# Sample attention slots: turning and multiplying the probabilities in pairs of blocks, and moving the pooled turns behind the last value products

## The edit

In slots 2 to 7 the turns of the probabilities are issued in pairs (0 and 1, 2 and 3, 4 and 5), and so are the products with the values; each pair of products follows some other work. `turn_pooled` now follows the products of blocks 4 and 5 instead of standing ahead of the product of block 5. The table of turns and ACT's copies follow the new order. SP's, POOL's and DVE's lists are as before.

```diff
-                     ("p", k, 0), ("p", k, 1), ("window", m, 0), ("p", k, 2), ("u", turned_before(t, 2), 0), ("keys", f, 2),
-                     ("o", o, 0), ("o", o, 1), ("p", k, 3), ("y", y, 0), ("y", y, 1), ("p", k, 4), ("y", y, 2), ("u", turned_before(t, 3), 0), ("keys", f, 3),
-                     ("y", y, 3), ("p", k, 5), ("u", NU - 1 if t == 1 else None, 0), ("pooled", f, 0), ("y", y, 4), ("y", y, 5))
+                     ("p", k, 0), ("p", k, 1), ("window", m, 0), ("u", turned_before(t, 2), 0), ("keys", f, 2),
+                     ("o", o, 0), ("o", o, 1), ("p", k, 2), ("p", k, 3), ("y", y, 0), ("y", y, 1), ("y", y, 2), ("u", turned_before(t, 3), 0), ("keys", f, 3),
+                     ("y", y, 3), ("p", k, 4), ("p", k, 5), ("u", NU - 1 if t == 1 else None, 0), ("pooled", f, 0), ("y", y, 4), ("y", y, 5))
...
                         turn_p(k, 0)
                         turn_p(k, 1)
-                        times_v(k, 0)
                     if m is not None:
                         turn_recent(m)
                     scores(f, 1)
                     if m is not None:
                         turn_pc(m)
                     if k is not None:
-                        turn_p(k, 2)
+                        times_v(k, 0)
                         times_v(k, 1)
...
                     if k is not None:
+                        turn_p(k, 2)
                         turn_p(k, 3)
-                        times_v(k, 2)
                     if with_y:
                         turn_y(0)
                     scores(f, 2)
...
                     if k is not None:
-                        turn_p(k, 4)
+                        times_v(k, 2)
                         times_v(k, 3)
                     if with_y:
                         turn_y(2)
...
                     if k is not None:
+                        turn_p(k, 4)
                         turn_p(k, 5)
-                        times_v(k, 4)
                     scores(f, 3)
                     if t == 1:
                         turn_unit(NU - 1)
+                    if k is not None:
+                        times_v(k, 4)
+                        times_v(k, 5)
                     turn_pooled(f)
                     if with_y:
                         turn_y(4)
-                    if k is not None:
-                        times_v(k, 5)
...
-                    if k is not None:
-                        copy_p(k, 2)
                     copy_ahead(t, 2)
                     copy_keys(f, 2)
...
                     if k is not None:
+                        copy_p(k, 2)
                         copy_p(k, 3)
                     if with_y:
                         gelu_y(0)
                         gelu_y(1)
-                    if k is not None:
-                        copy_p(k, 4)
-                    if with_y:
                         gelu_y(2)
...
                         gelu_y(3)
                         round_tile(act, job_glu, 0, 0)
                     if k is not None:
+                        copy_p(k, 4)
                         copy_p(k, 5)
```

## What the kernel has to compute

```
s2 = einsum('bqgnd,bgqksd->bgnqks', qg, kg) * scale - slopes * dsel      # scores of the selected blocks
p2 = softmax(s2)
o_s = einsum('bgnqks,bgqksd->bqgnd', p2, vg)                             # probabilities times values
o_w = window attention over the last 512 positions, same form
```

## The kernel as it stood

| | |
|---|---|
| median of 3 runs | 2070.92 us (2070.55 to 2072.81) |
| the profiled execution | 2067.7 us |
| its span, first to last instruction | 2065.9 us |
| PE busy | 2000.7 us, 97% of the span |
| DVE, ACT, POOL busy | 51%, 39%, 6% |
| granted clock of TensorE over the span | 0.993 of full speed |

### Profiler output for the unedited kernel

The page is one execution under the profiler, slowest core; times in us unless marked ns, Lnnn a source line. Parts: engine busy times, 40 slices in busy tenths (PEclk is TensorE's granted clock), DMA queues, the critical chain, the costliest instruction groups (busy, mean ns, idle before and its releaser), DMA issues.

```text
span 2065.9 us, 38827 instructions
## 1 busy us (share of the span) xinstructions
PE 2000.7 (97%) x15876; PEld 1889.8 (91%) x15876; DVE 1062.6 (51%) x1664; ACT 802.7 (39%) x1141; POOL 133.8 (6%) x215
## 2 busy tenths in 40 slices
PE   7999999998989999999999999999999999999997
PEld 7999988988876666999999999999999999999997
DVE  5444586874655555556544444444444444444443
ACT  5232333342446667544334333233323333233344
POOL 1033000021011111000010000000000000000011
PEclk9999999999999999999999999999999999999999
DMA  7755544666377998466555445655556545555543
GB/s 192 206 156 163 137 118 124 165 143 185 96 299 281 361 379 286 127 188 228 143 151 149 147 142 159 180 149 151 161 141 182 157 142 159 174 155 150 162 129 119
DMA packets 556660, 363.42 MB, mean 176 GB/s; under 512 B 69906, under 2 KB 535267, under 8 KB 555715
## 3 DMA queue, kind: packets, MB, share of 16 engines
q1 hardware_dynamic: 475810, 312.95, 49.5%
q10 hardware_dynamic: 76912, 39.66, 7.2%
q0 software_dynamic: 3824, 9.30, 1.5%
HBM read 344.14 MB, written 22.32 MB: 177 GB/s over the span
## 4 chain that ended last, share of the span: by engine, by line
PE 63%; issue 3%; DVE 2%; DMA 1%; ACT 1%; SPq 0%; POOL 0%; POOLq 0%; ACTq 0%; DVEq 0%
PE bank L276 57%; PE bank L1969 1%; PE bank L1891 1%; PE bank L1900 1%; DMA arena<-in_cache_kv_dram 1%; PE bank L2007 1%; DVE w_lo L252 1%; PE bank L1978 0%; ACT w_hi L247 0%; PE bank L1922 0%; DMA w_raw<-in_w_gate_dram 0%; PE bank L1940 0%; PE bank L2237 0%; DMA actF<-y_scratch 0%; PE bank L2053 0%
## 5 line engine op out<-in xcount | busy, mean ns | idle before, releaser
L276 PE MATMUL bank<-hx,w_hi 128*128 128x320 f32 x3072 | 676.5, 309 | 2.2 <-DVE w_lo L252 2.1
L252 DVE TENSOR_TENSOR w_lo<-w_raw,w_hi 128x2048 fp32r<-128x2048 f32 (+2 forms) x222 | 464.0, 2090 | 342.7 <-ACT w_hi L247 342.6
L276 PE MATMUL bank<-act,w_hi 128*128 128x320 f32 x2432 | 537.0, 310 | 3.2 <-DVE w_lo L252 2.4
L276 PEld LDWEIGHTS bank<-hx,w_hi 128*128 128x128 f32 x3072 | 513.7, 188 | 3.2 <-issue 3.0
L247 ACT CAST w_hi<-w_raw 128x2048 fp32r<-128x2048 f32 (+2 forms) x222 | 385.8, 1738 | 317.1 <-PE bank L276 301.3
L276 PE MATMUL bank<-hx,w_lo 128*128 128x320 f32 x1536 | 474.6, 309 | 0.0
L276 PEld LDWEIGHTS bank<-act,w_hi 128*128 128x128 f32 x2432 | 406.1, 188 | 4.7 <-DVE w_lo L252 3.1
L276 PE MATMUL bank<-act,w_lo 128*128 128x320 f32 x1216 | 375.7, 309 | 0.0
L276 PEld LDWEIGHTS bank<-hx,w_lo 128*128 128x128 f32 x1536 | 288.3, 188 | 0.0
L730 PE MATMUL bank<-actr,half_hi 128*128 128x320 f32 x1024 | 230.6, 313 | 5.5 <-DVE half_lo L699 5.4
L276 PEld LDWEIGHTS bank<-act,w_lo 128*128 128x128 f32 x1216 | 228.3, 188 | 0.0
(11 more groups left out here) (415 smaller groups left out, 1720.4 us busy)
## 6 DMA issues: line engine op xcount, KB each, us to landing
arena<-in_cache_kv_dram SPq DMA_DIRECT2D x120, 512.0 KB, 6.6
w_raw<-in_w_gate_dram SPq DMA_DIRECT2D x44, 1024.0 KB, 5.2
w_raw<-in_w_up_dram SPq DMA_DIRECT2D x44, 1024.0 KB, 5.2
w_raw<-in_w_down_dram SPq DMA_DIRECT2D x64, 704.0 KB, 4.5
half_raw<-in_w_in_dram ACTq DMA_DIRECT2D x61, 512.0 KB, 4.0
w_raw<-in_w_in_dram SPq DMA_DIRECT2D x20, 1024.0 KB, 5.1
w_raw<-in_w_glu_dram SPq DMA_DIRECT2D x32, 512.0 KB, 5.0
w_raw<-in_w_out_dram SPq DMA_DIRECT2D x16, 1024.0 KB, 5.7
```

The costliest lines, as they stand in the source:

```text
L252: nc.vector.tensor_tensor(w_lo[s][:, 0:job.kt * job.width], raw[s][:, 0:job.kt * job.width], w_hi[s][:, 0:job.kt * job.width].bitcast(F32) ...
L276: mm = pe.matmul(bank[:, 0:NT], w[s][:, at:at + P], x[:, kk, :], start=first and k == 0 and m == 0, stop=final and k == job.kt - 1 and m == 2)
```

## A guess before measuring

PE, busy nearly everywhere, was taken as the bound, with slot 7 a relay across engines. 0 (slots) + 5.6 (relay) + 1.8 (clock) = +7.4 us on the median of 2070.92 gives 2078.3 us, range 2073.0 to 2083.0.

## Measured

Change in run time: +0.49%.

| | before | after |
|---|---|---|
| median, both timed together (6 runs each) | 2070.64 us | 2079.64 us (2078.01 to 2083.09) |
| ratio | | 1.0049, 95% interval 1.0039 to 1.0059 |
| the profiled execution | 2067.7 us | 2083.09 us |
| its span | 2065.9 us | 2081.3 us |
| PE busy | 2000.7 us | 2010.3 us |

The changed kernel is slower by 8 to 12 us; the forecast was 2078.3 us, in a range from 2073.0 to 2083.0.

The account below looks back on a forecast made before the run.

Parts of the forecast that it names:

- Slots 2 to 6, 0 us: Slots 2 to 6: PE's 0.24 us wait for ACT's copy only changes its line; all waits together gain 0.
- the 0.32: Each slot: pooled turns' 0.32 us wait for DVE's copy goes, but the 0.36 product no longer covers ACT's gelu.
- The bound by DVE: Slots 2 to 6: POOL's copies slow L2672 by 0.53 us; taken as 0, at most 2.7 us loss over five slots.
- late pages: Rival: page loads issued 2.24 us later make PE wait in slots 3 to 6; +4, 2082 us; chance 0.08.
- Step 1: Slot 7: the product of block 0 moves 2.24 us later, behind window turns, a score and the compressed turn.
- Step 2: Slot 7: POOL's copy and y's loads follow block 0's product; PE's wait for y grows from 0.69 to 3.6 us.
- Step 3: Slot 7: block 2's product comes after y's first turn, 5.82 us later; the first w_glu tile's load moves with it.
- Step 4: Slot 7: ACT's rounding waits for the tile, copies of blocks 4 and 5 behind it; PE waits some 3 us.
- The relay's 5.6 us: Slot 7: chain of value product, POOL copy, SP load and PE costs 5.6 us, landings giving 5.0 to 6.0.
- The clock, 1.8 us: Slot 7: new PE waits bring one stretch at 1.2 GHz; 1.8 us taken, between 0 and some 4.5.
- short landings: Rival, slot 7: loads of y and the tile land sooner, relay costs some 3.5 us; 2074.4 us; chance 0.12.
- the pairs pay: Rival: six slots lose their 0.24 and 0.32 us waits, -3.4, slot 7 costs nothing; 2067.5 us; chance 0.07.

Follow-up runs that it names:

- e1: Kernel before with the change in slots 2 to 6 only, slot 7 in the old order; ratio to before 1.0014 (1.0004-1.0025).
- e2: Kernel before with the change in slot 7 only, slots 2 to 6 in the old order; ratio to before 1.0027 (1.0017-1.0038).
- e6: Changed kernel, but only half the columns of the last sample's pages are loaded; ratio to before 1.0040 (1.0022-1.0058).
- e12: Changed kernel with 24 extra constant turns ahead of y's first turn and 40 ahead of block 4's product in slot 7; 2079.29 us.
- e9: Changed kernel with block 0's product back in every slot; in slot 7 block 2's product ahead of y, ACT's copies ahead of rounding; ratio to before 0.9993.
- e11: Kernel before; ACT copies pooled sums, products of blocks 4 and 5 follow pooled turns, compressed scores precede block 0's product; 2066.53 us.
- e4: Changed kernel, but in slot 7 ACT copies blocks 4 and 5 ahead of rounding the first w_glu tile; 2080.27 us.
- e8: Changed kernel with 20 extra constant turns ahead of y's first turn and 20 ahead of block 4's product in slot 7; 2080.62 us.

## Afterwards

### Why the prediction was right, and where it was not

**Slots 2 to 6, 0 us: the steps held, the sum did not.** The 0.24 us went to L2041 (0.33), the 0.32 to the gelu (0.49), and a slot became 0.14 us shorter. The bound by DVE came true and cost nothing. POOL and DVE before, then in the changed kernel, where L2672 is L2669:

```profile
722.88 1.04 POOL L1831 COPY arena<-arena 128x1024 f32<-128x1024 f32 x1 [1.36 <-PE bank L2007]
723.46 0.50 DVE L2672 TENSOR_SCALAR cst<-cst 128x32 f32<-128x32 f32 x1
```

```profile
725.28 2.03 POOL L1831 COPY arena<-arena 128x1024 f32<-128x1024 f32 x2 [4.93 <-PE bank L2007]
726.33 1.02 DVE L2669 TENSOR_SCALAR cst<-cst 128x32 f32<-128x32 f32 x1
```

Alone L2672 takes 0.18 us (the shortest of its eight before). So it stood beside one copy already, which the prediction overlooked; beside two in a row it took 0.52 us longer, and the pooled turns still waited for nothing. The Trainium skill (SBUF — State Buffer, Who interferes with whom) says that the loser of the port blocks for the whole of the other's instruction. The trace agrees: in both rows the operation ends 0.04 us behind the end of a copy (723.96 to 723.92, 727.35 to 727.31). What failed is that the sum of the slots has only PE's waits for ACT and DVE as terms. e1 shows 0.8 to 5.2 us for these slots, on two ways, and by the transfers beside them both lead through the DMA engines: PE stops in some slots (for its own instructions, as it seems), and y lands late, behind the pages. The prediction had the pages as a rival ("late pages"), but looked for the price on the page turns of slots 3 to 6; no wait came there.

**Step 1** held: y is issued 2.40 us later against PE (2.24 expected).

**Step 2** held in size, not in its parts: a wait of 3.6 us was expected, 3.11 came, and the stop of 0.87 ahead of it made PE arrive later. It reckoned that y lands as long behind its issue as before. But with the pages in time (e2) the later issue made y land only 1.4 us later against PE, as the profiles named under e6 suggest because the pages had held y before; with the pages late, 2.9.

**Step 3** was mis-sized by the clock: the tile was asked for 6.55 us behind the first turn of y (804.04 to 810.59), not 4.09; at full clock, in e2, it was 4.18 (801.48 to 805.66).

**Step 4** held: the rounding waited for the transfer, and the wait for ACT's copy was 3.20 us (some 3 expected). The relay's 5.6 us: 5.82 in e2's profile, of which about 1 is the lower clock, and 6.9 in e12's, without the lower clock but with the pages late.

**The clock, 1.8 us:** two stretches came where one was counted, and the profiled slot 7 was 3.2 us longer than e12's, which has neither. By the times e12 is 0.07% (1.4 us) below the changed kernel, well inside the intervals, so the 1.8 is neither shown nor refused.

**The total** of 7.4 us against 8 to 12 measured: the relay as predicted, and on top of it the slots' 0.8 to 5.2, which had been left at 0. That the forecast of 2078.3 lies 1.3 us from the measured 2079.64 is in part luck: a price that was left out and one that the times don't show stand in for each other. Of the rivals, "short landings" is refused by the 1.56 us of waiting for the tile, "the pairs pay" by the gelu's 0.49, and "late pages" came about through y.

### What to carry to other kernels

When a product is moved, follow who is released by it: here two products that release buffers moved by 2 to 6 us, and through a copy, a load and a cast this came back on PE as two waits of 3 us. In e9, which puts the products and the copies back, both are gone. Where the DMA engines are full in the profile (share 1.0), count them as a bound beside the busiest engine: pages that were issued later here were not caught up, and y landed later behind them, as the instruction packets seem to. And look for a way to take a small wait's cause off the waiting path: e11 does so with ACT's copy, beside two moves of products that cover the other waits, and is 2 to 6 us faster than before.

### What the runs showed of the hardware

- Instructions (PE's, as it seems) arrive as 16 KB packets on the same DMA engines as the data. With these at a share of 0.87 to 1.08 (from 6 to 1.3 us ahead of PE's going on), PE stood still for 0.31 to 0.87 us, 17 times in seven kernels, each time going on 1.25 to 1.61 us after such a packet. Full DMA engines alone don't do it: the kernel before has a share of 0.94 from 713 to 718 us, in slot 4, and no stop. The Trainium skill (Runtime: NRT & Kernel Launch, Instruction fetch mechanics) says that blocks of 16 KB are fetched ahead and that crossing into the next is mostly hidden; the size agrees with the 16 KB packets, the hiding held in the slots with the old order and not in these 17.
- The clock doesn't follow from the length of one wait: it fell to 0.50 behind waits of 1.95 (e4), 2.12 (e1) and 2.41 us (e8), and did not behind 2.74 (e2) and 2.94 us (e6).
- The mask add of DVE (128x2048, two inputs from SBUF) took 3.05 us beside the second of two POOL copies in slot 7 of the changed kernel, 2.29 in its other slots, where the copies had ended.
